# Output factors split between VectorE and GpSimd, with more buffers for gate tiles and kernel pieces and earlier weight casts

### What does this kernel compute?

```python
h = rms_norm(x, norm_w)
u_a, z_a, q, k, v, z_b, g = split(h @ w_in)            # 512, 512, 1536, 512, 512, 512, 2048 columns
# attention: three dilated banded patterns, 8 slots of 64, merged by their log-sum-exp
attn = merge(dilated_band_attention(rope(rms_norm(q)), rope(rms_norm(k)), v))
y_b  = (attn * silu(z_b)) @ w_proj_attn
# state space: 32 groups, 64 states, two directions
y_s  = gelu(Re(C_f x_f) + Re(C_b x_b) + D * u_a)       # x: linear recurrence over the tokens
val, gate = split(y_s @ w_glu + b_glu)
y_a  = (val * sigmoid(gate) * silu(z_a)) @ w_proj_ssm
out  = x + (sigmoid(g_a) * y_a + sigmoid(g_b) * y_b) @ w_out
```

### What was edited?

The first four output factors are computed by VectorE, with scratch tiles of its own (SC), before it copies the first results of the ring EARLY; GpSimd does the other twelve. The buffers Kall become eight and zas four. The casts of later weights are issued at earlier steps of the scan. In the sync queue the first two gate tiles are loaded ahead of the four quarters of silu(z_b), and wps behind them, as its place is now shared with zas. Two semaphores are merged into others.

```diff
+NCA = 4
+    M.SC = [sb("SC%d" % i, P2_ + 4096 + 2304 * i, [128, 4, 9, 16], F32) for i in range(2)]
-    M.Kall = [sb("Kall%d" % i, TMP + 1920 * i, [16, 4, 15, 16], BF16) for i in range(2)]
+    M.Kall = [sb("Kall%d" % i, VA0 + 1920 * i, [16, 4, 15, 16], BF16) for i in range(8)]
-    M.zas = [sb("zas%d" % i, TMP + 8192 + 2048 * i, [128, 512], F32) for i in range(2)]
+    M.zas = [sb("zas%d" % i, TMP + a, [128, 512], F32) for i, a in enumerate((0, 2048, 8192, 10240))]
...
 # sync_program
-        Y.wait_ge(S("d_kall0"), 64)
-        Y.wait_ge(S("d_kall1"), 64)
+        Y.wait_ge(S("d_kall"), 128)
         for t in range(8):
             Y.dma_start(out=M.Wt[16 * t:16 * t + 16]...
         Y.wait_ge(S("c_late"), 128)
-        for nm, t, src in (("wglu", M.wglu, wglu_d), ("wps", M.wps, wps_d)):
-            Y.dma_start(out=t[:], in_=src).then_inc(S("d_" + nm), 16)
-        for i, n in enumerate((96, 80, 80)):
-            Y.wait_ge(S("d_szb%d" % i), n)
-        for i in range(2):
-            Y.wait_ge(S("d_zas%d" % i), 128)
+        Y.dma_start(out=M.wglu[:], in_=wglu_d).then_inc(S("d_wglu"), 16)
+        for i in range(4):
+            Y.wait_ge(S("d_zas%d" % i), 64)
+        load_za(0)
+        load_za(1)
         for v in range(4):
             if v:
                 Y.wait_ge(S("hbz"), v)
             Y.dma_start(out=M.szr[:], in_=szb_d[v]).then_inc(S("d_szr"), 16)
-        for n in range(16):
+        Y.dma_start(out=M.wps[:], in_=wps_d).then_inc(S("d_wps"), 16)
+        for n in range(2, 16):
             load_za(n)
...
 # gpsimd_program
-        for n in range(16):
-            dst, c1, f1, c2, f2 = output_factors(n // 2)[n % 2]
+        for n in range(16 - NCA):
+            dst, c1, f1, c2, f2 = output_factors((NCA + n) // 2)[n % 2]
...
-            if k in (19, 24, 29, 34, 39):
-                store_WA(3, (k - 19) // 5)
-            if k == 44:
+            if k in (17, 21, 25, 29, 33):
+                store_WA(3, (k - 17) // 4)
+            if k == 37:
                 rows(wglu_d, "w_glu", "c_late")
-            if k == 50:
+            if k == 42:
                 rows(wps_d, "w_proj_ssm", "c_late")
-            if k == 56:
+            if k == 47:
                 rows(wpa_d, "w_proj_attn", "c_late")
-            if k in (62, 68, 74, 80):
-                i = (k - 62) // 6
+            if k in (52, 57, 62, 67):
+                i = (k - 52) // 5
                 w_in_cols(wg_d[i], (4096, 5120, 4608, 5632)[i], 512, "c_late")
-            if k == 86:
+            if k == 72:
                 rows(wo_d, "w_out", "c_late")
...
 # scalar_program, fourth head pair
-                    if n >= 2:
-                        A.wait_ge(S("d_zas%d" % (n % 2)), 16 * (n // 2))
-                    A.activation(out=M.zas[n % 2][:], in_=ps[n % 3][:], func=AF.Copy).then_inc(S("za_ev"), 1)
+                    if n >= 4:
+                        A.wait_ge(S("d_zas%d" % (n % 4)), 16 * (n // 4))
+                    A.activation(out=M.zas[n % 4][:], in_=ps[n % 3][:], func=AF.Copy).then_inc(S("za_ev"), 1)
...
 # vector_program
         V.wait_ge(S("bb"), 2)
+        V.wait_ge(S("ct"), 8)
+        for n in range(NCA):
+            dst, c1, f1, c2, f2 = output_factors(n // 2)[n % 2]
+            if n:
+                V.wait_ge(S("ca"), n)
+            else:
+                V.wait_ge(S("bbb"), 1)
+                V.wait_ge(S("m8"), 8)
+            tt(M.SC[0][:], c1, f1, ALU.mult).then_inc(S("cam"), 1)
+            tt(M.SC[1][:], c2, f2, ALU.mult).then_inc(S("cam"), 1)
+            V.wait_ge(S("cam"), 2 * n + 2)
+            tt(dst, M.SC[0][:], M.SC[1][:], ALU.subtract).then_inc(S("ca"), 1)
...
 # k_evac
-            if u >= 2:
-                V.wait_ge(S("d_kall%d" % (u % 2)), 16 * (u // 2))
-            V.tensor_copy(out=M.Kall[u % 2][:, :, 0:7, :], in_=pbw[:, :, 0:7, :])
+            if u == 0:
+                V.wait_ge(S("pv"), 48)
+                V.wait_ge(S("d_vin"), 768)
+            V.tensor_copy(out=M.Kall[u][:, :, 0:7, :], in_=pbw[:, :, 0:7, :])
```

More of the change, by code:

```diff
@@ L398, in v_orders @@
             if hp == 1:
-                Y.wait_ge(S("ga"), 16)
+                Y.wait_ge(S("ga"), 16 - NCA)
+                Y.wait_ge(S("ca"), NCA)
                 for i, n in enumerate((96, 80, 80)):
@@ L472, in load_za @@
             Y.dma_start(out=M.zal[ZAL[n]][:], in_=za_d[n]).then_inc(S("d_zal%d" % (n % 2) if n < 10 else "d_zall"), 16)
-        for n in range(16):
+        Y.wait_ge(S("pq"), 64)
+        Y.wait_ge(S("v_mm"), 16)
+        Y.dma_start(out=M.wza[:], in_=wza_d).then_inc(S("d_wza"), 16)
+        Y.wait_ge(S("tr"), 64)
+        Y.wait_ge(S("pv"), 48)
+        Y.wait_ge(S("d_ut"), 16)
+        Y.dma_start(out=M.UTr[:].rearrange("p g c -> p (g c)"), in_=ut_d).then_inc(S("d_ssm"), 16)
+        for u in range(8):
+            Y.wait_ge(S("kall"), u + 1)
+            Y.dma_start(out=kall_d[:, 8 * (u // 2) + u % 2:8 * (u // 2) + 8:2], in_=M.Kall[u][:]).then_inc(S("d_kall"), 16)
+        Y.wait_ge(S("d_kall"), 128)
+        for t in range(8):
+            Y.dma_start(out=M.Wt[16 * t:16 * t + 16].rearrange("p g (t h) -> p g t h", t=8),
+                        in_=kall_d[:, :, 7 - t:15 - t, :]).then_inc(S("d_ssm"), 16)
+        Y.wait_ge(S("c_late"), 128)
+        Y.dma_start(out=M.wglu[:], in_=wglu_d).then_inc(S("d_wglu"), 16)
[3 more added lines that the diff above has]
+        load_za(1)
+        for v in range(4):
+            if v:
+                Y.wait_ge(S("hbz"), v)
+            Y.dma_start(out=M.szr[:], in_=szb_d[v]).then_inc(S("d_szr"), 16)
+        Y.dma_start(out=M.wps[:], in_=wps_d).then_inc(S("d_wps"), 16)
+        for n in range(2, 16):
             load_za(n)
@@ L609, in gpsimd_program @@
             gt(dst, M.SCG[0][:], M.SCG[1][:], ALU.subtract).then_inc(S("ga"), 1)
-        G.wait_ge(S("ga"), 16)
+        G.wait_ge(S("ga"), 16 - NCA)
+        G.wait_ge(S("ca"), NCA)
         G.memset(M.PRD[0][:], 0.0).then_inc(S("m16"), 1)
@@ L745, in state_input @@
             ins.then_inc(S("u_mm"), 1)
-        T.wait_ge(S("d_ll"), 48)
+        T.wait_ge(S("d_ll"), 64)
         T.wait_ge(S("dt_exp"), 1)
@@ L753, in tensor_program @@
         ins.then_inc(S("ll_tr"), 1)
-        T.wait_ge(S("d_id"), 16)
         x_tile(0)
@@ L900, in k_group @@
                 T.wait_ge(S("bbk"), 1)
-                T.wait_ge(S("ga"), 16)
+                T.wait_ge(S("ga"), 16 - NCA)
+                T.wait_ge(S("ca"), NCA)
                 T.wait_ge(S("qkt"), 64)
@@ L1110, in scalar_program @@
         A.dma_start(out=M.identf[:], in_=dr["c_identf"]).then_inc(S("d_ll"), 16)
-        A.dma_start(out=M.ident[:], in_=dr["c_ident"]).then_inc(S("d_id"), 16)
+        A.dma_start(out=M.ident[:], in_=dr["c_ident"]).then_inc(S("d_ll"), 16)
         for ri, nm in enumerate(("ssm_lam_re", "ssm_lam_im")):
@@ L1202, in scalar_program @@
                     A.wait_ge(S("bbb"), 1)
+                    A.wait_ge(S("ca"), NCA)
                 k = 2 * n + d
@@ L1245, in scalar_program @@
                     A.wait_ge(S("za_mm"), n + 1)
-                    if n >= 2:
-                        A.wait_ge(S("d_zas%d" % (n % 2)), 16 * (n // 2))
-                    A.activation(out=M.zas[n % 2][:], in_=ps[n % 3][:], func=AF.Copy).then_inc(S("za_ev"), 1)
+                    if n >= 4:
+                        A.wait_ge(S("d_zas%d" % (n % 4)), 16 * (n // 4))
+                    A.activation(out=M.zas[n % 4][:], in_=ps[n % 3][:], func=AF.Copy).then_inc(S("za_ev"), 1)
                     A.wait_ge(S("za_ev"), n + 1)
-                    A.dma_start(out=za_d[n], in_=M.zas[n % 2][:]).then_inc(S("d_zas%d" % (n % 2)), 16)
+                    A.dma_start(out=za_d[n], in_=M.zas[n % 4][:]).then_inc(S("d_zas%d" % (n % 4)), 16)
                 if hp < 3:
@@ L1377, in vector_program @@
         V.wait_ge(S("dt"), 1)
-        tt(M.E1[:], M.LRI[:], M.DT[:].unsqueeze(1).broadcast_to([128, 2, 32]), ALU.mult).then_inc(S("e1"), 1)
+        tt(M.E1[:], M.LRI[:], M.DT[:].unsqueeze(1).broadcast_to([128, 2, 32]), ALU.mult).then_inc(S("zm"), 1)
         an, ki, kf = M.pan[:], M.pki[:], M.pkf[:]
@@ L1384, in angles_first @@
             V.wait_ge(S("d_tau"), 16)
-            V.wait_ge(S("e1"), 1)
+            V.wait_ge(S("zm"), 5)
             tt(M.pex[:], M.tau[:], M.E1[:, 0, :].unsqueeze(1).broadcast_to([128, 9, 32]), ALU.mult).then_inc(S("pw_e"), 1)
@@ L1475, in k_evac @@
             V.wait_ge(S("k_mm"), u + 1)
-            if u >= 2:
-                V.wait_ge(S("d_kall%d" % (u % 2)), 16 * (u // 2))
-            V.tensor_copy(out=M.Kall[u % 2][:, :, 0:7, :], in_=pbw[:, :, 0:7, :])
-            V.tensor_copy(out=M.Kall[u % 2][:, :, 8:15, :], in_=pf[:, :, 1:8, :])
+            if u == 0:
+                V.wait_ge(S("pv"), 48)
+                V.wait_ge(S("d_vin"), 768)
+            V.tensor_copy(out=M.Kall[u][:, :, 0:7, :], in_=pbw[:, :, 0:7, :])
+            V.tensor_copy(out=M.Kall[u][:, :, 8:15, :], in_=pf[:, :, 1:8, :])
             V.wait_ge(S("dm"), u + 1)
@@ L1482, in k_evac @@
```

(4 more changed lines are left out.)

### What did one profiled run look like?

One profiled execution on the slowest core, in us unless ns is written; L12 is line 12 of the kernel. 1 busy time (PEld: TensorE's weight loads), 2 busy tenths in 40 slices (PEclk: granted clock), 3 DMA queues, 4 the chain that ended last, 5 costly groups with the idle time before them and its releaser, 6 DMA issues.

```text
span 834.5 us, 18492 instructions; the slowest of 8 cores (821.2 to 834.5 us)
## 1 busy us (share of the span) xinstructions
PE 718.6 (86%) x5707; PEld 407.9 (49%) x5785; DVE 481.3 (58%) x873; ACT 412.0 (49%) x838; POOL 485.1 (58%) x947
## 2 busy tenths in 40 slices
PE   1556899999998999799869978699998998999986
PEld 1534567344555665555644545456443443443432
DVE  3499653774789578858975535473732432332432
ACT  4688766664677468757864455446420120220220
POOL 0199999999999999999999999600000000000000
PEclk9999999887887789999987998999999999999999
DMA  5948457315564245666768291347501402304204
GB/s 174 255 156 159 48 60 137 140 46 65 62 86 89 24 61 86 134 95 92 105 110 221 79 221 40 114 140 226 205 1 50 152 2 81 122 0 127 76 1 151
DMA packets 108663, 87.45 MB, mean 105 GB/s; under 512 B 78336, under 2 KB 93016, under 8 KB 106712
## 3 DMA queue, kind: packets, MB, share of 16 engines
q1 hardware_dynamic: 80088, 65.27, 28.7%
q0 software_dynamic: 25504, 16.52, 15.1%
q10 hardware_dynamic: 2976, 4.49, 1.6%
HBM read 83.66 MB, written 33.54 MB: 140 GB/s over the span
## 4 chain that ended last, share of the span: by engine, by line
PE 68%; DVE 8%; ACT 8%; issue 7%; DMA 7%; ACTq 1%; SPq 1%; DVEq 0%
PE ps L310 67%; ACT PT L1241 2%; DMA za_d<-zas 2%; DVE xnb L1314 2%; DMA xin<-x 1%; DVE HB L1308 1%; DMA ldt<-ssm_log_dt 1%; DMA szr<-szb_d 1%; ACT rden L1219 1%; DVE nst L1321 1%; ACT rden L1218 1%; DVE qbf L1308 1%; DMA out<-xres 1%; ACT sq L1074 1%; DMA vtok<-VA 0%
## 5 line engine op out<-in xcount | busy, mean ns | idle before, releaser
L310 PE MATMUL ps<-WA,xnT 128*128 128x512 bf16 (+1 forms) x987 | 158.6, 315 | 23.5 <-DVE qbf L1308 14.5
L310 PEld LDWEIGHTS ps<-WA,xnT 128*128 128x128 bf16 x1024 | 81.4, 103 | 91.9 <-issue 59.0
L310 PE MATMUL ps<-xnT,wg 128*128 128x512 bf16 x502 | 115.0, 379 | 0.6
L1301 ACT ACTIVATE sga<-ps,bias 128x512 f32<-128x512 f32 x32 | 22.0, 687 | 140.5 <-PE ps L310 140.4
L1241 ACT ACTIVATE PT<-ps 128x1024 bf16<-128x1024 f32 (+2 forms) x64 | 61.2, 957 | 37.8 <-PE ps L310 37.1
L310 PEld LDWEIGHTS ps<-xnT,wg 128*128 128x128 bf16 x512 | 50.0, 98 | 60.7 <-issue 0.5
L1308 DVE TENSOR_TENSOR PT<-PT,s_band 128x1024 bf16<-128x1024 bf16 (+2 forms) x64 | 52.3, 817 | 46.7 <-ACT PT L1241 46.4
L508 POOL TENSOR_TENSOR SX<-SUE,PRE 128x64 bf16<-128x64 f32 x127 | 72.1, 568 | 0.3 <-POOL NEWR L508 0.2
L310 PE MATMUL ps<-wo,mixT 128*128 128x512 bf16 x252 | 61.9, 408 | 11.1 <-DVE mixT L1308 10.9
L310 PE MATMUL ps<-QKT 64*128 64x128 bf16 (+3 forms) x624 | 50.3, 289 | 20.3 <-ACT PT L1241 16.7
L508 POOL TENSOR_TENSOR PRD<-M,NEWR 128x128 f32<-128x128 f32 x127 | 62.8, 495 | 0.1
(11 more groups left out here) (186 smaller groups left out, 1488.2 us busy)
## 6 DMA issues: line engine op xcount, KB each, us to landing
xin<-x SPq DMA_DIRECT2D x16, 512.0 KB, 5.7
xres<-x SPq DMA_DIRECT2D x16, 512.0 KB, 4.1
out<-xres SPq DMA_DIRECT2D x16, 512.0 KB, 4.8
VA<-vtok SPq DMA_DIRECT2D x64, 64.0 KB, 4.2
wg_d<-w_in POOLq DMA_DIRECT2D x4, 1024.0 KB, 9.6
za_d<-zas ACTq DMA_DIRECT2D x16, 256.0 KB, 2.9
zal<-za_d SPq DMA_DIRECT2D x16, 256.0 KB, 3.2
wg<-wg_d SPq DMA_DIRECT2D x4, 1024.0 KB, 13.6
```

Of the source, the lines that this page charges most:

```text
L310: return T.matmul(out, lhsT, rhs, start=start, stop=stop, skip_group_check=True)
L1301: A.activation(out=M.sga[n % 2][:], in_=pt[:], func=AF.Sigmoid, bias=M.bgate[:, k:k + 1]).then_inc(S(kind), 1)
```

### How fast was the old version?

| what | value |
|---|---|
| three timed runs | 832.18, 840.82, 876.02 us; median 840.82 |
| profiled execution, its own time | 835.58 us |
| its span on the slowest core | 834.5 us (cores 821.2 to 834.5) |
| busy share of the span: TensorE, VectorE, ScalarE, GpSimd | 86%, 58%, 49%, 58% |
| chain that ended last, by engine | PE 68%, DVE 8%, ACT 8%, DMA 7%, issue 7% |
| za_d<-zas on that chain | 2% |
| szr<-szb_d on that chain | 1% |
| GpSimd product SCG<-CT,pwr 128x576 f32, mean of 16 | 1220 ns |
| VectorE product m<-ps,sga 128x512 f32, mean of 32 | 691 ns |

### Did it help?

The edit saved 0.67% of the run time.

The changed kernel took 828.45 us (median of 9 runs, 825.66 to 877.17) beside 836.65 us for the kernel before; the ratio is 0.9933, 95% interval 0.9905 to 0.9962, so it is about 5.6 us faster. Medians here are over all runs, while ratios leave out executions in which one die ran at a lower clock. The profiled execution took 828.99 us, its slowest core 827.6 us.

A forecast was written before the change was run, and what follows sets the result against it. TensorE was taken to bound the kernel over most of its span (68% of the chain). 835.6 - 6.5 (zas wait) - 0.5 (gate tile loads) = 828.6, plus about 1 us for casts: 829.5 us predicted, range 822 to 838.

The forecast's parts named there:

- The main reason given: Fourth head pair: four zas buffers remove nearly all of ScalarE's 6.5 us wait, the largest gain in the sum.
- worth nothing directly: Scan start: four fewer GpSimd factors start it at most some 7 us earlier, but the chain does not lead to its end.
- the forecast of at most 7: Scan start: it also needs VectorE's last recurrence input, at about 192.9, so it starts at most some 7 us earlier.
- The 6.5 us of the fourth head pair: ScalarE's wait for two zas buffers: four cover two more steps, so nearly all of the 6.5 us goes.
- VectorE's price: VectorE's twelve added operations: an estimated 10 us at 0.69 us per product, in an idle stretch of 18.8 us.
- no cost: VectorE's twelve operations, an estimated 10 us, fit its 18.8 us idle stretch and so add no time.
- The casts, 1 us of loss: Under the attention: casts packed more densely add about 1 us to the total.
- The strong way to the other side: Middle head pairs: earlier casts delay value reorderings and weight reloads some 3 us each, ending near 838 us, no faster.
- The loads of the first gate tiles ahead of silu(z_b): Loading gate tiles earlier gains 0.5 us; VectorE needs silu(z_b)'s fourth quarter first, which should land at about the same time.
- The waits for the Kall buffers: Kall buffers: nothing waits for them, as none appears among the large waits.

### Why the time came out as forecast, and the reasons did not

The time forecast, 829.5 us, and the direction were met (828.45 us). The main reason given was not: two missed steps cancelled, and that is luck.

**The factors "worth nothing directly".** The forecast reasoned that the scan on GpSimd was not on the chain of waits, so four factors less were worth nothing by themselves. This step failed, and the moved factors are the main cause of the measured gain: with the four factors alone put back on GpSimd the kernel took 838.95 us, ratio 1.0044 (1.0017 to 1.0071) to the kernel before; with them on VectorE and the buffers and casts put back instead it took 825.82 us, 0.9865 (0.9813 to 0.9917). The moved factors let the scan start 5 us earlier (198.5 to 193.2 on a mean of the cores; the forecast of at most 7 held).

What waits for the scan is the second block of state-space outputs in LATE. Before, the scan ended at 535.5 on average and TensorE was ready for that block at 541.9, so on average there was room. But on one of eight cores the scan was the last to arrive (a wait of 1.9 us), and on two more it ended 0.1 us before TensorE was ready: there TensorE waited 1.6 us for VectorE, of whose products one had taken 1.55 us beside GpSimd's last copy (0.68 us once GpSimd was done). On these three cores the stretch from the second block to the mix ran at the lower clock, 50 us for 39; with the buffers and casts put back and the factors on VectorE none did. The one chain on the page was the chain of another core, which had no such wait.

That clock is one part of the gain. Six cores of the kernel before ran the attention at a granted clock of 0.93 to 0.96 (two at 0.86). Compared with these six, the kernel with the buffers and casts put back began the mix 10.5 us earlier on a mean of its cores: 5.7 us came from the stretch at the lower clock, and 4.7 us from an earlier second block, as the fourth head pair took 5 us less. For the second part no run shows the reason. The casts are issued at steps of the scan and move with it (the last one landed 17 us behind the first gate tile's copy, for 22 before), and the new order of the loads stayed in both runs and was not put back alone.

**The 6.5 us of the fourth head pair.** The forecast gave nearly all of ScalarE's wait for the two zas buffers, through which it stores the gate tiles, to the total. The wait was read from the slowest core; over the cores it was 6.3 to 16.9 us. The stretch itself shortened by more: from the first gate tile's copy to LATE it took 59 us on the mean, and before 71 on six cores (the other two, which ran the attention ahead of it at a granted clock of 0.86, took 64). But the step from there to the end failed. TensorE then came to the scan's end too early and waited for it: with the factors on GpSimd it was ready 16 us earlier than before, began the second block of outputs at the same time (541.9 for 542.7), and lost 7 us more behind the wait, as all eight cores ran at the lower clock. On top of the moved factors, the buffers and casts add nothing that can be measured (828.45 us with them, 825.82 us without).

**VectorE's price.** The estimate of 10 us for its twelve operations, in 18.8 us of idle time, was mis-sized: they took 19.9 us, up to 1.78 us each, for 0.69 us of the product with one operand in PSUM that it was worked out from. They filled the gap, so "no cost" failed too: VectorE's work behind them began about 2 us later on a mean of the cores (141.9 for 139.9), and GpSimd, done with its factors, waits for the end of that work to start the scan (6.35 us on the slowest core). Both engines were slower side by side: GpSimd's products for its own factors took 1.49 to 1.74 us beside VectorE's and 1.21 to 1.22 us behind them, on all eight cores. The Trainium skill, page "GPSIMD Engine Reference", section "Key points", says that GpSimd shares its SBUF interfaces with VectorE, with contention for VectorE instructions that have two SBUF inputs; the trace agrees, as VectorE's had two, and GpSimd's products fell from some 1.6 us to 1.2 us when they ended.

**The casts, 1 us of loss.** No loss shows: with the casts alone put back the kernel took 829.32 us, ratio 0.9906 (0.9868 to 0.9944), which cannot be told from the changed kernel's 0.9933. In the fourth head pair the sign was missed. The earlier casts took the last cast, 23 us in the air, out of it: the gate stores landed after medians of 2.1 to 2.6 us on the eight cores, for 2.1 to 5.5 before. Either the early casts or the added buffers shorten that stretch (60.8 and 59.4 us alone, 66.1 with neither). The strong way to the other side, delayed value reorderings, happened without a price: the loads of the fourth head pair's values took a median of 4.7 to 10.0 us by core, for 3.2 to 5.7 before, but TensorE did not wait for them on any core, and from the start of attention to the first gate tile it took 239 us, for 240 before on those six cores.

**Smaller steps.** The loads of the first gate tiles ahead of silu(z_b) were put at 0.5 us. On a mean of the cores the time from the start of LATE to the first gated product is 28.0 us before and 28.6 after, so no gain shows there: VectorE's last szr product, not the gate tile, ends that wait, as the forecast had it. The order alone was not tried. The waits for the Kall buffers were put at nothing: that was read from the slowest core; on six others VectorE waited 5.8 to 8.4 us for those stores before. With the buffers alone put back the kernel took 828.21 us, so nothing of it shows in the time.

**What the wait costs.** The changed kernel's limit is now the end of the scan on most cores: on six of eight it released TensorE, after waits of 0.9 to 8.5 us. Without the scan's last eight steps the kernel took 822.39 us, and in its profiled execution no core ran the stretch behind at the lower clock (five of eight do in the changed kernel, none with the buffers and casts put back). Products put into the wait brought seven of eight cores to the higher clock, without a measurable gain in time, as one slow core sets the metric.

### What carries over to other kernels?

An engine that is off the chain on the slowest core can be the limit on the others: read how close each join of two long strands is (here the scan's end and TensorE's arrival, 6 us apart on the mean but within 2 us on three cores) on every core before a strand is called free. When two strands meet, shorten the one that arrives last; shortening the other only lengthens a wait, and on TensorE a wait can lower the clock for the work behind it and make the kernel slower than it was. A total that comes out as forecast shows nothing about its terms, so put each part back alone.

### What the hardware did that was not expected

- Behind its wait ahead of the second block TensorE ran the stretch to the mix in 48 to 51 us at a mean granted clock of 0.67 to 0.72 on some cores, and in 39 to 41 us at 0.96 to 1.00 on the others: some 11 us, more than any wait of the changed kernel itself (at most 8.5 us). On one core of the changed kernel the clock was 1.00 before a wait of 3.9 us and 0.68 in the 51 us behind it. It is not tied to GpSimd: two cores of the kernel before had waited 1.60 us for VectorE and took 50.2 us at 0.69. Nor does every such wait lead to it: a core of the changed kernel waited 1.60 us for VectorE and took 39.2 us at 1.00. What decides between the two was not settled.
- VectorE's products of 128x576 f32 with both inputs in SBUF took 1.02 to 1.78 us beside a working GpSimd, and GpSimd's took 1.49 to 1.74 us there, for 1.22 us without VectorE's. In LATE, VectorE's product of 128x512 f32 with both inputs in SBUF took 1.55 us beside GpSimd's last copy and 0.68 us behind it.
- GpSimd's 128 scan steps took 336.9 us before, 339.7 in the changed kernel and 342.7 with the factors back on GpSimd; why was not settled.
